# Four query heads of the first tile ahead of the expert rows, the second tile's norm between them, and prompt scaling 512 columns wide

**Profile.** One profiled execution on the slowest core, in us unless ns is written; L12 is line 12 of the kernel. 1 busy time (PEld: TensorE's weight loads), 2 busy tenths in 40 slices (PEclk: granted clock), 3 DMA queues, 4 the chain that ended last, 5 costly groups with the idle time before them and its releaser, 6 DMA issues.

```text
span 2365.6 us, 30571 instructions
## 1 busy us (share of the span) xinstructions
PE 2009.0 (85%) x10334; PEld 838.1 (35%) x10334; DVE 1663.7 (70%) x3941; ACT 301.3 (13%) x655; POOL 1283.3 (54%) x1562
## 2 busy tenths in 40 slices
PE   5999999988889997888889779999777777777777
PEld 4444454453545676532333123333111111111111
DVE  3797798775655438766676786667787988677753
ACT  2112222232112112111000100101000000000000
POOL 0342233214443324666667666767675777777774
PEclk8999999979999998999999999999999999999999
DMA  8786676689767748999999999999998999999997
GB/s 304 254 288 201 207 240 214 200 294 319 259 234 252 238 155 296 382 407 405 402 406 406 401 390 383 400 403 410 411 409 341 386 410 409 409 409 402 410 409 282
DMA packets 264650, 794.62 MB, mean 336 GB/s; under 512 B 33328, under 2 KB 64788, under 8 KB 263992
## 3 DMA queue, kind: packets, MB, share of 16 engines
q0 software_dynamic: 191008, 680.63, 76.3%
q1 hardware_dynamic: 73504, 112.20, 13.6%
HBM read 781.60 MB, written 11.11 MB: 335 GB/s over the span
## 4 chain that ended last, share of the span: by engine, by line
PE 37%; DMA 22%; POOL 20%; issue 10%; DVE 9%; ACT 1%; SPq 0%; PEld 0%; POOLq 0%; PEldq 0%; DVEq 0%; ACTq 0%
POOL arena L995 20%; DMA arena<-in_peer_v,arena 16%; PE banks L1020 12%; PE banks L1641 5%; PE banks L1309 3%; DVE arena L2913 3%; PE banks L1171 2%; PE banks L1438 2%; PE banks L1176 2%; DMA arena<-in_peer_u,arena 2%; DMA arena<-in_cache_v 2%; DMA arena<-in_w_ada 2%; PE banks L1026 1%; PE banks L1162 1%; PE banks L1163 1%
## 5 line engine op out<-in xcount | busy, mean ns | idle before, releaser
L1641 PE MATMUL banks<-arena 128*32 128x512 f32 x2048 | 932.3, 606 | 251.2 <-DMA arena<-in_peer_v,arena 247.2
L2913 DVE CUSTOM_DVE_ANT_0 arena<-arena,banks 128x1024 f32<-128x1024 f32 x496 | 602.1, 1216 | 297.7 <-DMA arena<-in_peer_u,arena 294.6
L995 POOL DMA_INDIRECT arena<-in_peer_v,arena x520 | 498.5, 959 | 239.0 <-issue 137.6
L995 POOL DMA_INDIRECT arena<-in_peer_u,arena x520 | 501.0, 964 | 231.7 <-issue 142.4
L1641 PEld LDWEIGHTS banks<-arena 128*32 128x32 f32 x2048 | 182.8, 110 | 918.0 <-DMA arena<-in_peer_v,arena 524.6
L1020 PE MATMUL banks<-arena 128*128 128x128 f32 (+6 forms) x1512 | 377.6, 405 | 9.5 <-DMA arena<-in_peer_wq 3.2
L971 POOL DMA_DIRECT2D arena<-in_cache_k x256 | 137.4, 537 | 330.2 <-DVE arena L2147 226.8
L1709 ACT ACTIVATE arena<-banks 128x512 f32<-128x512 f32 (+12 forms) x360 | 154.9, 430 | 1188.2 <-PE banks L1672 346.4
L1020 PEld LDWEIGHTS banks<-arena 128*128 128x128 f32 (+2 forms) x1512 | 235.0, 190 | 152.5 <-issue 135.0
L971 POOL DMA_DIRECT2D arena<-in_cache_v x256 | 137.3, 537 | 230.0 <-PE banks L1309 173.3
L2142 DVE TENSOR_TENSOR arena<-arena 128x512 f32<-128x512 f32 x256 | 175.9, 687 | 21.8 <-DMA arena<-scratch_queries 18.6
(11 more groups left out here) (302 smaller groups left out, 1629.7 us busy)
## 6 DMA issues: line engine op xcount, KB each, us to landing
arena<-in_cache_k POOLq DMA_DIRECT2D x256, 256.0 KB, 3.4
arena<-in_cache_v POOLq DMA_DIRECT2D x256, 256.0 KB, 4.4
arena<-in_w_ada SPq DMA_DIRECT2D x12, 2048.0 KB, 13.8
arena<-in_w_in SPq DMA_DIRECT2D x10, 2048.0 KB, 13.2
arena<-in_peer_wq SPq DMA_DIRECT2D x16, 1024.0 KB, 17.2
arena<-in_peer_u,arena POOLq DMA_INDIRECT x520, 12.3
arena<-in_peer_v,arena POOLq DMA_INDIRECT x520, 12.5
scratch_gates<-arena SPq DMA_DIRECT2D x16, 256.0 KB, 3.6
```

The costliest lines, as they stand in the source:

```text
L995: nc.gpsimd.indirect_dma_start(gathered[:, j, :], None, tables[kind[0]][:, :], OFF(ap=index, axis=0)).then_inc(row_in[j], 16)
L1641: ins = mm(acc[u][32 * j:32 * (j + 1), :], spread[:, n % 2, b, :], gathered_row(("v", t, x))[:, 512 * u:512 * (u + 1)], start=x < 4, stop= ...
L2913: release(nc.vector.tensor_tensor_reduce(out=row, in0=row, in1=h2[:, t, :] if x < WIDE_AT else h2_wide, scale=1.0, scalar=0.0, op0=MUL, op ...
```

**Timings so far.**

| | before |
|---|---|
| time, median of 3 | 2368.94 us (2363.01 to 2369.36) |
| profiled execution | 2367.24 us, span 2365.6 us |
| TensorE matmul busy | 2009.0 us (85%) |
| VectorE busy | 1663.7 us (70%) |
| GpSimd busy | 1283.3 us (54%) |
| HBM read | 781.60 MB |
| indirect DMA of `peer_u` and `peer_v` | 520 and 520 |
| chain of waits, by engine | PE 37%, DMA 22%, POOL 20%, issue 10%, DVE 9% |

**Task.**

```python
sh1, sc1, g1, sh2, sc2, g2 = split(silu(c) @ w_ada + b_ada)
h  = x * (1 + sc1) + sh1                    # prompt scaling: 512 x 1024
z  = h @ w_in                               # RWKV-7 | attention | two gates
A, B = rwkv7(z), forgetting_attention(z)    # the samples read 4096 cached positions each
m  = sigmoid(gA) * (A @ w_up_a) + sigmoid(gB) * (B @ w_up_b)
x1 = LN(alpha * x + g1 * (m @ w_o))
h2 = x1 * (1 + sc2) + sh2
# PEER: 8 heads, 128 + 128 keys, the best 16 of 16384 experts per token and head
q  = h2 @ peer_wq                           # 256 columns a head
s1, s2 = q[..., :128] @ keys1.T, q[..., 128:] @ keys2.T
idx, gate = top16_of_sums(top16(s1), top16(s2))
act = gelu(h2 . u_tab[idx])                 # one 4 KB row per token, head and choice
y  = LN(alpha * x1 + g2 * sum(gate * act * v_tab[idx]))
```

**Patch.** At the front, the prompt's transposes are grouped by block of 128 features (`x0` to `x7`, each 128 x 512 of a bank of its own) rather than by tile and half. The first four are put ahead of the last turn of the modulations, and each is scaled by one instruction of 512 columns, the even ones on ScalarE, the odd on VectorE, where it was four of 128 columns for each.

In PEER, the query weights of heads 2 and 3 (`wq0_2`, `wq0_3`, 1 MB each) no longer pass through the ring of late weights: SyncE loads them once, behind the constants, into the rows of tiles 2 and 3 of `x1` and `h2`, which are not yet in use. TensorE and ScalarE do queries and scores of heads 0 to 3 of tile 0 before the slots, then the rest of tile 1's output product. VectorE starts the slots after `choose(0, 0)` and `choose(0, 1)`; tile 1's output rows and norm (`first_tile(1)` before) now lie between the slots of heads 0 and 1, `normal_rows` in heads 5 and 6. Tile 1's turn and queries are at slots 33 to 41, the other heads from 42 on, a step a slot; the second group of tiles is 8 slots later all through (`MIX_AT` to `ASK_AT`).

```diff
--- before.py
+++ after.py
@@ -221,14 +221,19 @@
-QUERIES = [("p", 0, 0), ("s", 0, 0), ("out", 1, 0), ("p", 0, 1), ("s", 0, 1), ("turn", 1, 0), ("p", 1, 0), ("p", 1, 1), ("s", 1, 0)]
-for _h in range(2, PH):
-    QUERIES += [("p", 0, _h), ("s", 1, _h - 1), ("p", 1, _h), ("s", 0, _h)]
+HELD = 4
+QUERIES = [(_what, 0, _h) for _h in range(HELD) for _what in "ps"]
+QUERIES.append(("out", 1, 0))
+EAGER = len(QUERIES)
+TILE_AT = 33
+QUERIES.append(("turn", 1, 0))
+QUERIES += [(_what, 1, _h) for _h in range(HELD) for _what in "ps"]
+QUERY_AT = [-1] * EAGER + [TILE_AT + _i for _i in range(1 + 2 * HELD)]
+for _h in range(HELD, PH):
+    QUERIES += [("p", 0, _h)] + [("s", 1, _h - 1)] * (_h > HELD) + [("p", 1, _h), ("s", 0, _h)]
+    QUERY_AT += [TILE_AT + 9 + 4 * (_h - HELD) + _i for _i in range(3 + (_h > HELD))]
 QUERIES.append(("s", 1, PH - 1))
-EAGER = 9
-QUERY_AT = [-1] * EAGER + [2 * _i for _i in range(len(QUERIES) - EAGER)]
+QUERY_AT.append(TILE_AT + 9 + 4 * (PH - HELD))
@@ -266,7 +271,9 @@
     ring("c_t", "ada0", "par", "ada1", "adat0", "suffix", *[f"bias{u}" for u in range(4)], "shift_t")
-    ring("ada2", "adat1", "ada3", "adat2", "adat3", *[f"x{t}_{u}" for t in range(NT) for u in range(2)], "xs")
+    ring("ada2", "adat1", "xs", "x2", "x3", "ada3", "adat2", "adat3")
+    for k, bank in ((0, 6), (1, 7), (4, 4), (5, 5), (6, 0), (7, 1)):
+        fixed(bank, f"x{k}")
@@ -356,7 +363,7 @@
     for i, name in enumerate(names):
-        wide = wide and name != f"pq0_{QUERIES[EAGER][1]}_{2 * QUERIES[EAGER][2]}"
+        wide = wide and name != "h21_0"
         fixed((i + 3) % 5 if wide else i % 2, name)
@@ -396,11 +403,11 @@
-MIX_AT = 55
-OUT_AT = 102
-NORM_AT = (152, 160, 168)
-TURN_AT = (162, 170, 178)
-ASK_AT = 180
+MIX_AT = 63
+OUT_AT = 110
+NORM_AT = (160, 168, 176)
+TURN_AT = (170, 178, 186)
+ASK_AT = 188
 DONE_AT = 64
@@ -500,7 +507,7 @@
         r_sb, state, o_t = blocks("r_sb", NC), blocks("state", NC), blocks("o_t", NC)
-        n2, mixed, sg = buf("x1")[:, 2 * D:2 * D + NC * SPAN].rearrange("p (c t) -> p c t", c=NC), blocks("mixed", KD), blocks("sg", 3)
+        n2, mixed, sg = buf("qp").rearrange("p (c t) -> p c t", c=NC), blocks("mixed", KD), blocks("sg", 3)
         so_rows = buf("mixed")[0:8, 0:W]
@@ -645,7 +652,7 @@
             LATE_WEIGHTS += [(f"wq{i}_{h}", wqv[:, :, 256 * h:256 * (h + 1)], f"pq{i}_{2 * h + 1}" if i else f"pq0_1_{2 * h + 1}")
-                             for h in range(PH)]
+                             for h in range(PH) if i or h < 2 or h >= HELD]
         LATE_AT = {name: i for i, (name, _, _) in enumerate(LATE_WEIGHTS)}
@@ -653,6 +660,10 @@
             return buf(("wkv", "wkv_tmp")[u - 2]).rearrange("p (c a n) -> p c a n", c=NC, n=256)
+        def held_query(h):
+            return buf(("x1", "h2")[h - 2])[:, 2 * D:4 * D].rearrange("p (k n) -> p k n", k=KD)
@@ -897,6 +908,8 @@
             load(buf("const_d"), consts[:, CONST_D:CONST_COLS], blocks_in)
+            for h in range(2, HELD):
+                load(held_query(h), wqv[:, :, 256 * h:256 * (h + 1)], blocks_in)
             sp.wait_ge(stored, OUTPUTS[0])
@@ -925,8 +938,9 @@
                 for h in range(PH):
-                    if h + 2 < PH:
-                        late_weights(f"wq{g}_{h + 2}")
+                    ahead = h + (2 if g else HELD)
+                    if ahead < PH:
+                        late_weights(f"wq{g}_{ahead}")
                     if g == 0 and h == 2:
@@ -974,10 +988,10 @@
             pool.wait_ge(an_in, 64)
-            nc.gpsimd.tensor_tensor(out=h2[:, 3, :], in0=ln[:, 1, :], in1=bc[:, 2, :], op=ALU.mult).then_inc(folded, 1)
+            nc.gpsimd.tensor_tensor(out=h2[:, 4, :], in0=ln[:, 1, :], in1=bc[:, 2, :], op=ALU.mult).then_inc(folded, 1)
             pool.wait_ge(folded, 1)
             nc.gpsimd.tensor_tensor(out=bc[:, 2, :], in0=ln[:, 0, :], in1=bc[:, 2, :], op=ALU.mult).then_inc(folded, 1)
-            nc.gpsimd.tensor_tensor(out=bc[:, 1, :], in0=bc[:, 1, :], in1=h2[:, 3, :], op=ALU.add).then_inc(folded, 1)
+            nc.gpsimd.tensor_tensor(out=bc[:, 1, :], in0=bc[:, 1, :], in1=h2[:, 4, :], op=ALU.add).then_inc(folded, 1)
             pool.wait_ge(folded, 3)
@@ -1076,6 +1090,14 @@
+            def turn_x(k):
+                o = begin(f"x{k}")
+                for t in range(NT):
+                    at = t * D + k * P
+                    ins = turn(o[:, P * t:P * (t + 1)], buf("x_rows")[:, at:at + P])
+                end(ins, f"x{k}")
             for j in range(4):
@@ -1086,19 +1108,17 @@
                     shift_turn()
+                if j == 2:
+                    pe.wait_ge(x_in, 32)
+                    o = begin("xs")
+                    for k in range(KD):
+                        ins = turn(o[:, NS * k:NS * (k + 1)], buf("xs_rows")[0:8, P * k:P * (k + 1)])
+                    end(ins, "xs")
+                    for k in range(4):
+                        turn_x(k)
             turn_ada(3)
-            pe.wait_ge(x_in, 32)
-            for t in range(NT):
-                for u in range(2):
-                    o = begin(f"x{t}_{u}")
-                    for k in range(4):
-                        at = t * D + (4 * u + k) * P
-                        ins = turn(o[:, P * k:P * (k + 1)], buf("x_rows")[:, at:at + P])
-                    end(ins, f"x{t}_{u}")
-            o = begin("xs")
-            for k in range(KD):
-                ins = turn(o[:, NS * k:NS * (k + 1)], buf("xs_rows")[0:8, P * k:P * (k + 1)])
-            end(ins, "xs")
+            for k in range(4, KD):
+                turn_x(k)
             end_phase(pe, LOAD)
@@ -1550,7 +1570,9 @@
                             read(pe, f"h2{t}_1")
-                        w = late_weight(f"wq0_{h}")
+                        if h == 2 and t == 0:
+                            pe.wait_ge(blocks_in, 16 * (HELD - 1))
+                        w = held_query(h) if 2 <= h < HELD else late_weight(f"wq0_{h}")
                         for e in range(2):
@@ -1674,14 +1696,14 @@
             next(first)
-            pe.wait_ge(blocks_in, 16)
+            pe.wait_ge(blocks_in, 16 * (HELD - 1))
             for x in range(NT * SLOTS + LAG):
                 next(rest, None)
-                if x % TOP == 4 and x // TOP + 1 < HEADS:
+                if x % TOP == 12 and x // TOP + 1 < HEADS:
                     index_columns(x // TOP + 1)
@@ -1727,10 +1749,8 @@
             act.wait_ge(ada_ready, 1)
-            for t in range(NT):
-                for k in range(4):
-                    take(f"x{t}_0", h_t[:, k, P * t:P * (t + 1)], bank(f"x{t}_0")[:, P * k:P * (k + 1)],
-                         ACT.Identity, last=k == 3, scale=ada_t[:, 8 + k, 8:9], bias=ada_t[:, k, 8:9])
+            for k in range(0, KD, 2):
+                take(f"x{k}", h_t[:, k, 0:T], bank(f"x{k}")[:, :], ACT.Identity, scale=ada_t[:, 8 + k, 8:9], bias=ada_t[:, k, 8:9])
             end_phase(act, LOAD)
@@ -1974,8 +1994,6 @@
                     if what == "turn":
-                        gate_exp(0)
-                        root(1, P, 2)
                         turned(1, 1)
@@ -2050,7 +2068,7 @@
             widen(0)
-            gate_exp(1)
+            gate_exp(0)
             for x in range(NT * SLOTS + LAG):
@@ -2064,8 +2082,10 @@
                     take(f"wt{n}", spread[:, n % 2], bank(f"wt{n}")[:, :].rearrange("p (b c) -> p b c", b=TOP))
-                if x % TOP == TOP - 1 and x // TOP + 2 < HEADS:
-                    gate_exp(x // TOP + 2)
+                if x % TOP == 11 and x // TOP + 1 < HEADS:
+                    gate_exp(x // TOP + 1)
+                if x == TILE_AT - 6:
+                    root(1, P, 2)
                 if x == TOP * SAMPLE_GATES + 24:
@@ -2120,15 +2140,13 @@
             link(nc.vector.tensor_scalar_add(ada_t[:, 8:16, :], ada_t[:, 8:16, :], 1.0), signal=ada_ready, at=1)
-            for t in range(NT):
-                full(dve, f"x{t}_1")
-                for k in range(4, KD):
-                    link(ts(h_t[:, k, P * t:P * (t + 1)], bank(f"x{t}_1")[:, P * (k - 4):P * (k - 3)],
-                            ada_t[:, 8 + k, 8:9], ada_t[:, k, 8:9], MUL, ADD), job=f"x{t}_1" if k == KD - 1 else None)
             full(dve, "xs")
             link(tt(hs_pad[:, :, 0:NS], h_t[:, :, T:TT], ada_t[:, 0:8, 0:8], ADD))
+            for k in range(1, KD, 2):
+                full(dve, f"x{k}")
+                link(ts(h_t[:, k, 0:T], bank(f"x{k}")[:, :], ada_t[:, 8 + k, 8:9], ada_t[:, k, 8:9], MUL, ADD), job=f"x{k}")
             end_phase(dve, LOAD)
@@ -2472,13 +2490,14 @@
-            def inverse_deviation(t, n):
+            def inverse_deviation(t, n, apart=1):
                 nc.vector.bn_aggr(stats[0:n, 12 + 3 * t:14 + 3 * t], stats[0:n, 0:12]).then_inc(var_ready, 1)
-                yield
+                for _ in range(apart):
+                    yield
                 dve.wait_ge(root_ready, at)
@@ -2579,6 +2598,20 @@
+            def second_projected():
+                for u in range(4):
```

(28 more changed lines are left out.)

**Estimate beforehand.** From about 895 us to the end the kernel was taken as bound by expert-row transfers at 407 GB/s. Terms of -5 (front), -5 (query weights) and -4 us (slot start) summed to -14 us: 2355 us, range 2347 to 2363.

**Outcome.** The kernel now needs 0.62% more time.

| | before | after |
|---|---|---|
| time, median | 2365.64 us (10 runs, 2361.51 to 2370.59) | 2380.56 us (9 runs, 2377.14 to 2386.24) |
| profiled execution | 2367.24 us, span 2365.6 us | 2385.86 us, span 2384.2 us |
| TensorE, VectorE busy | 2009.0, 1663.7 us | 2004.0, 1663.7 us |
| HBM read | 781.60 MB | 781.60 MB |
| chain of waits | PE 37%, DMA 22%, POOL 20% | PE 42%, DMA 23%, POOL 16% |

The ratio is 1.0062, 95% interval 1.0049 to 1.0074: about 15 us slower. The bytes read and VectorE's work are the same; TensorE's share of the chain (the steps that, followed back from the last instruction, set the end) has grown. The profiled execution of the changed kernel is a long one of its kind (its median is 5 us lower), so differences of a few us between single traces are not read.

A forecast was written before the change was run, and what follows sets the result against it.

The forecast's parts named there:

- moved work later hides, as VectorE there has 14.2 us of 20: Start of the expert slots: work moved to later slots was to be hidden, VectorE being busy 14.2 us of 20 there.
- The rival: Slots 42 to 57: TensorE waits for query weights, 5 us a head for four heads, ring empties; about 2375 us.
- slower by over 0.3%: Whole kernel: outcome of a time more than 0.3% longer than before, chance 0.04.
- The first term: Front: prompt scaling in eight 512-column instructions, some 2.5 us on each engine, ending near 49 us; -5 us.
- The second term: Expert stage: 2 MB of query weights leave the saturated transfers for 870 to 890 us; -5 us.
- The third term: Start of slots, 910 to 970 us: dots about 9 us earlier, half of 7 us lost transfer time back; -4 us.

**Why the prediction was wrong.**

The prediction was 2355 us, in a range of 2347 to 2363, from three gains: a shorter prompt scaling (-5), 2 MB of weights out of the saturated stage (-5), and a better filled start of the slots (-4). The time was 2380.56 us against 2365.64.

**The main cause.** The change moved query work of TensorE out of the only part of the expert stage where TensorE is free into a part where it has almost no room, and at the same time delayed the start of that stage. In the kernel before TensorE did nine query products between 906 and 961 us, before it had rows of values to add up. In the changed kernel it is busy 0.0 and 2.65 us of the 20 from 910 and from 930 us, because the products of tile 1, which need a norm that is now spread between the slots, and with them those of heads 4 to 7 are placed from slot 33 on. There they fall one into every second slot (before: every fourth), each with 3.77 us beside 1.83 us of values, against 2.6 us of transfers. TensorE is busy 80 us of 80 from 990 us on, and between the 60th and the 116th request 21 us are lost. In bytes, the changed kernel moved 4.7 MB less than the kernel before from 890 to 970 us (11 us at 407 GB/s) and 3.7 MB less from 970 to 1070 us (9 us), after a lead of 2.1 MB (5 us): some 15 us behind by 1070 us. Later it loses another 6 us at a norm (below) and gains about as much back, from the 116th to the 380th request. With the products between the slots cut to an eighth the kernel took 2374.2 us, 7.6 us less by the ratios (the difference of two ratios to the kernel before, times 2366 us, here and below, known to about 4 us either way); the same cut in the kernel before gave 3 us, so about 4 us belong to the packing itself. No single cause is the bulk of the slowdown: the two that follow are of the same size.

**The late start.** GpSimd may not request a row before the second half of tile 1's output product is done. The change put that behind four heads of queries, and the first request came at 906.88 instead of 895.41 us, 11.5 us later. With the product put back early, its results in banks that no query needs, the kernel took 2374.19 us, 7.1 us less by the ratios. The prediction followed VectorE's order, and did not look at this wait in front of the first request, although it stands in the code four lines above the wait for the indices.

**A copy ahead of a root.** Moving the second group of tiles by 8 slots put a query's copy on ScalarE, at slot 200, just ahead of the square root for the first output norm. VectorE then waited 12.0 us for it, 7.0 before. With these queries one slot later the wait was 3.9 us and the kernel took 2376.72 us, 4.7 us less by the ratios. The prediction gave the shift by 8 slots no price.

The three edits together gave 2362.57 us, 19 us less by the ratios, as much as their single gains add up to. Less the 3 us that the cut gives in any case these are 16 us, and the change cost 15: they explain the slowdown within the measurement. What they do not bring back is the predicted gain of 14 us; the terms below say where it went, as far as is known.

**The step that failed** is "moved work later hides, as VectorE there has 14.2 us of 20". It looked at the wrong engine. In the stretch that it took this figure from, 990 to 1010 us of the kernel before, TensorE is busy 19.69 us of 20; where TensorE has time is in the stretches ahead, busy 10.91 us of 20 from 890 and 14.96 of 20 from 930 us. The sum that was missing takes one line: the change puts twelve query products of 3.8 us, 46 us, behind slot 33, and the room there is 2.6 - 1.9 = 0.7 us a slot, so that they need 65 slots and are given 25.

**The rival** of the prediction, 2375 us by a stall of TensorE at slots 42 to 57 for 20 us, had the place and about the size, and the wrong reason: it said that TensorE would wait for the weights. In the changed kernel TensorE shows no wait of any kind from 975 to 1075 us; with the products cut it waited 1.7 us for weights. The outcome "slower by over 0.3%" got a chance of 0.04. That 2375 lies near the measured 2380.56 is luck, not a confirmation.

**The first term** (-5 us in front, the scaling to end near 49 us) came out smaller at its source: the scaling ended at 51.0 us and the first projection started 2.9 us earlier. TensorE did the first four blocks' transposes ahead of the last product of the modulations, and that product, for which the kernel before had waited on its weights, started at 43.51 instead of 41.25 us. Without the modulations nothing can be scaled. Then the four blocks of each engine took 3.2 to 3.4 us, not 2.5. The lines, first of the kernel before, then of the one after:

```profile
41.25 2.63 PE L1047 MATMUL banks<-arena 128*32 128x128 f32 x64 [2.56 <-DMA arena<-in_w_ada]
```

```profile
38.55 5.03 PE L1040 MATMUL banks<-arena 128*128 128x128 f32 x25
43.51 2.25 PE L1061 MATMUL banks<-arena 128*32 128x128 f32 x64
```

Counted request by request, GpSimd's page requests run 4.5 us earlier in the changed kernel's trace up to 475 us, 2.4 us earlier at 634 us, and the last, at 841 us, is 1.3 us later. But the kernel before with its late query products cut, which is the same code up to there, has that last request 6.2 us later than the kernel before. So what is left of the front's gain at the expert stage cannot be read from single traces, and stays open.

**The second term** (-5 us for 2 MB of weights out of the full stage) saw only half of the move. The two weights do move in the stretch from 850 us, at 290 GB/s against 191 before, and the changed kernel is 2.1 MB ahead at 890 us. But in the kernel before they were not in the full stage: all six query weights after the first two were asked for from 911.64 to 970 us, where the transfers moved 389, 332 and 359 GB/s. The change took all of them out of that time, and asks for the other four from 983 us on, at full load, where 4.2 MB take 10.5 us. With all three edits the rows were 4.3 MB ahead of the kernel before at 970 us (23.98 against 19.64 MB since 890) and the weights 4.1 MB behind (6.15 MB less 2.1): level, which is where the gains of the second and the third term went. In the kernel with the products cut, SyncE's transfers between the 84th and the 116th request were 4.11 MB against 0.43 in the kernel before, 9 of the 12 us that it loses there. Rows and weights share the transfers: in that time the rows took 83.0% of the 16 DMA engines and SyncE's loads 20.1%, where the kernel before had 99.9% and 2.9%. This agrees with the Trainium skill, DMA: Bandwidth & Descriptors, section "Issuing engines are not separate DMA queues", by which transfers begun by ScalarE, SyncE or GpSimd run on the same 16 DMA engines and interleave.

**The third term** (-4 us at the start) expected the first dot product 9 us earlier. It came at 911.22 instead of 913.13 us, held back by the late start; with the output product in banks of its own the requests ran 7.8 us ahead of the kernel before at the 24th. So a better filled start was there to be had in rows, but it was no gain in bytes while the weights had left the same time, and the lead was spent when TensorE filled up.

**What to carry to other kernels.**

Before work is moved to a later place, add up that work for each engine over the slots it gets and compare it with the room there; an engine that is idle in the ramp (here from the first request at 895 us to the first rows of values at 961 us) and full in the steady state must get its side work in the ramp. Count bytes and not requests when loads are moved: transfers taken out of time with room and put into full time cost their whole length. When an order changes, list every wait in front of the first request of the stage, not only the one that was last in the old trace. A constant that shifts one engine's steps by a few slots can put a long wait ahead of a short step that another engine needs.

**What the runs showed that was not expected.**

Reusing a bank of PSUM (where TensorE writes its results) can undo a better order: with the output product early but its results in the rotation of the queries' banks, TensorE stood 13.3 us until VectorE had read them, and the kernel took 2386.63 us; with banks of their own 2374.19 us, 10 us less by the ratios.

While TensorE was nearly idle from 910 to 950 us its granted clock was 0.53 and 0.50, the lower of its two levels (1.2 GHz), and 1.00 from 970 us on. The first pair of products of 512 columns after the pause took 2.07 us, where a pair of the same line later took 1.02 us. From 957 to 975 us TensorE was waiting for rows again, so it was hardly the limit then; what the low clock cost was not measured.
